# TensorE's last round behind its loop, and the first expert pair's weight slots given back by halves

## The chip, the cores and the metric

One core of one Trainium2 chip. The time is device microseconds of one execution of the whole program, as a median of several; the kernel before takes 1419.26 us (three runs, 1418.47 to 1420.67).

## The reference

One decoder layer for 320 tokens (256 of a prompt, 64 of a sample group): a mixer (a state-space half and a linear-attention half), cross-attention, then a mixture of 32 experts, everything in float32 with width 1024. Nearly all of the weight bytes, and everything that this change touches, are in the experts:

```python
logits = x @ router_w + router_b
top_logit, top_e = lax.top_k(logits, TOP_K)      # 4 of 32
gate = jax.nn.softmax(top_logit)
# for the tokens of expert e:
h = xblk @ w_gu[e] + b_gu[e]                     # 1024 -> 2048
hg, hu = jnp.split(h, 2, axis=-1)
act = (clip(hu, -7, 7) + 1) * min(hg, 7) * sigmoid(1.702 * min(hg, 7))
y[token] += gate * (act @ w_down[e] + b_down[e]) # 1024 -> 1024
```

The reference gathers rows in blocks; the kernel may do it otherwise as long as the sums agree. After the experts come a residual addition and one RMSNorm.

## The kernel before, in words

The program is written by hand for five engines, each with an instruction stream of its own, tied by semaphores. The mixer and the attention take the first 470 us. Then come the experts, two at a time: one pass over a pair uses the upper 64 columns of TensorE's array for the one expert and the lower 64 for the other, so there are 16 pairs (`it` = 0 to 15), each for at most CAP = 64 tokens of an expert.

**A pair on TensorE** (`expert`, line 1165): the gate-up bias (`start_bias`), four blocks of 32 matmuls over the gate-up weights (j = 0 to 3, line 1194), the gathering of the next pair's token rows (line 1117), transposes, two blocks of 32 matmuls over the down weights (d = 0 and 1, line 1243), and a scatter of the results to the tokens (line 1263) that VectorE adds up (line 2242). For pair 0 (`first=True`) the scatter is not run at the pair's end; it is returned as a function and run inside pair 1, as `pending`, behind its block j = 0. The last pair (`last_pair`, line 1270) ends in the final norm instead of a scatter.

**The weights of a pair** are 12 loads of 2048 KB by SyncE's DMA queue: n = 0 to 7 for gate-up (two a block j, one for each expert of the pair), n = 8 to 11 for down (two a block d). They go round a ring of 8 slots (`slot_of`), but for load 8 of pair 0, which has a place of its own (`HOME`). A slot is free when TensorE has ended the block that reads it; SyncE waits for that before it issues the next load into it. The signals are `load_used` (after j = 0, 1, 2 and after d = 0), `psum_full[3]` (after j = 3) and `psum_full[4]` (after d = 1). So SyncE always issues loads in pairs of two: 9 and 10 of pair 0 after its j = 0, load 11 and load 0 of pair 1 after its j = 1 (`first_last_loads`), then pair 1's in `second_pair`, then `load_pair` in a loop. TensorE waits for a load's landing on `load_full` of its slot (`loaded`, line 1153).

**The order of pairs** is the same on every engine and is written in `all_passes` (line 429). For TensorE: pairs 0 and 1 straight (`first_two`), then a hardware loop of six passes of two pairs each (pairs 2 to 13), then `If(most > CAP)`, whose body repeats everything for experts with more than 64 tokens, and behind it pairs 14 and 15, the last round. With these inputs no expert has more than 64 tokens, so the body, which holds four pairs' worth of TensorE code, is jumped over.

Of the kernel before, what the change touches and what calls it, by code (L numbers as in the profile page):

```python
# [28 lines left out]
P = 128  # L29
# [18 lines left out]
CAP = 64  # L48
PASSES = T // CAP
# [36 lines left out]
CHUNK = 2048  # L86
# [26 lines left out]
ROUNDS = NP // 2  # L113
LOADS = SLOTS // 2 + 2
# [48 lines left out]
YB, HOME_LOAD, GFIN = HOME, 8, HG  # L163
assert _w.at <= RX and HTOK >= SMWO + SMW["router_w"][1] and BIAS >= MEMT
LOAD_AT = [EXTRA_AT[EXTRA.index(n)] if c is None else CHUNK * min(EXPERT_SLOT[c:c + 2]) for n, c in enumerate(LOAD_CHUNKS)]
# [131 lines left out]
def build(nc, a, o):  # L297

    with ExitStack() as ctx:
# [5 lines left out]
        def S(name):  # L305
            if name not in sems:
                sems[name] = ctx.enter_context(nc.semaphore(name))
            return sems[name]

        psum_full = [S(f"psum_full{i}") for i in range(8)]  # L310
        psum_free = [S(f"psum_free{i}") for i in range(8)]
        ring_full = [S(f"ring_full{i}") for i in range(SLOTS)]
        load_full = [S(f"extra_full{n}") if c is None else ring_full[EXPERT_SLOT[c]] for n, c in enumerate(LOAD_CHUNKS)]
        dense_loads = [0 if c is None else USES[EXPERT_SLOT[c]] for c in LOAD_CHUNKS]

        def view(at, *shape, lo=0, hi=P):
            n = int(np.prod(shape))
            v = BIG[lo:hi, at:at + n]
            names = "abcd"[:len(shape)]
            if len(shape) == 1:  # L320
                return v
            return v.rearrange(f"p ({' '.join(names)}) -> p {' '.join(names)}", **dict(zip(names, shape)))
# [103 lines left out]

            return eng.value_load(most_i32[0:1, 1:2], min_val=0, max_val=(PASSES - 1) * ROUNDS) + (ROUNDS - 1)

        def all_passes(eng, expert, last_pair, next_pass=None, first=None):

            def two(r, e, last=False):
                expert(r * 2, e * 2, r, 0)
                (last_pair if last else expert)(r * 2 + 1, e * 2 + 1, r, 1)

            if first:
                first()
            most = most_tokens(eng)
            final = last_round(eng)
            with eng.Fori(1 if first else 0, ROUNDS - 1) as e:
                two(e, e)  # L440
            with eng.If(most > CAP):
                with eng.Fori(1, PASSES) as p:
                    with eng.If(most > p * CAP):
                        two(p * ROUNDS - 1, ROUNDS - 1)
                        if next_pass:
                            next_pass(p)
                        with eng.Fori(0, ROUNDS - 1) as e:
                            two(p * ROUNDS + e, e)
            two(final, ROUNDS - 1, last=True)


# [39 lines left out]
        def nth(bank, use, it, back=0):  # L491

            ahead, each = PAIR_USES[bank]
            return it * each + (BANK_USES[bank] + ahead + USE[bank].index(use) + 1 - back * each)
# [5 lines left out]
        def slot_of(n, odd, first=False):  # L500

            return divmod(2 * 6 * odd + n - (0 if first and n < HOME_LOAD else 1), LOADS)

        block = ctx.enter_context(nc.Block())


        @block.sync
        def _(sp):
# [22 lines left out]
            def load_halves(e):  # L531

                for half in range(2):
                    for n in (10, 11):
                        rows = a["w_down"][e * 2 + n % 2, 4 * P:8 * P, :].rearrange("(p i) n -> p (i n)", i=4)
                        at = LOAD_AT[slot_of(n, 1)[1]] + half * CHUNK
                        sp.dma_start(view(at, CHUNK), rows[:, half * CHUNK:(half + 1) * CHUNK]).then_inc(S(f"last_half{half}"), 16)

            def load(n, e, odd, first=False):

                j, one = n // 2, e * 2 + n % 2
                src = a["w_gu"][one, j * 2 * P:(j + 1) * 2 * P, :].rearrange("(p i) n -> p (i n)", i=2) if j < 4 else \
                    a["w_down"][one, (j - 4) * 4 * P:(j - 3) * 4 * P, :].rearrange("(p i) n -> p (i n)", i=4)
                if first and n == HOME_LOAD:
                    to, full = HOME, S("home_full")
                else:
                    at = slot_of(n, odd, first)[1]
                    to, full = LOAD_AT[at], load_full[at]
                sp.dma_start(view(to, 2 * CHUNK), src).then_inc(full, 16)

            def last_loads(it, e, odd, last=False):

                for n in range(8, 12):
                    if n % 2 == 0:
                        sp.wait_ge(S("load_used"), it * 4 + (n - 8) // 2 + 1)
                    if last and n >= 10:
                        load_halves(e)
                        return
                    load(n, e, odd)

            def first_last_loads():

                for n in range(HOME_LOAD + 1, 12):
                    if n % 2:
                        sp.wait_ge(S("load_used"), (n - HOME_LOAD - 1) // 2 + 1)
                    load(n, 0, 0, first=True)

            for n, c in enumerate(LOAD_CHUNKS):
                if n == EXTRA[0]:
# [17 lines left out]

            def second_pair():

                for n in range(8):  # L590
                    if n == 1:
                        sp.wait_ge(S("load_used"), 3)
                    elif n == 3:
                        sp.wait_ge(psum_full[3], nth(3, "up", 0))
                    elif n == 5:
                        sp.wait_ge(S("load_used"), 4)
                    elif n == 6:
                        sp.wait_ge(psum_full[4], nth(4, "down", 0))
                    load(n, 1, 1)
                last_loads(1, 1, 1)  # L600

            def load_pair(it, e, odd, last=False):
# [18 lines left out]
            most = most_tokens(sp)  # L621
            final = last_round(sp)
# [28 lines left out]
        def _(pe):  # L651
# [44 lines left out]
            for k in range(KT):  # L696
                pe.wait_ge(S("xg"), k + 1)
                last = mm(b[:, 0:T], w[:, 0, k, :], xg[:, k, :], start=(k == 0), stop=(k == KT - 1))
# [235 lines left out]
            for job in RWKV_ORDER:  # L934
                kind, i = job[:-1], int(job[-1]) if job[-1].isdigit() else None
# [72 lines left out]
            for h in range(MH):  # L1008
                b = start_job(f"sp{h}")
                for t in range(2):  # L1010
                    for i in range(2):
                        last = mm(b[:, t * NM:(t + 1) * NM], qT[:, 2 * h + i, t * P:(t + 1) * P], mkT[:, 2 * h + i, :],
                                  start=(i == 0), stop=(i == 1))
# [138 lines left out]
            def loaded(n, r, odd, first=False):  # L1152

                if first and n == HOME_LOAD:
                    pe.wait_ge(S("home_full"), 16)
                    return HOME
                nth_use, at = slot_of(n, odd, first)
                pe.wait_ge(load_full[at], r * 48 + 16 * (dense_loads[at] + nth_use + 1))
                return LOAD_AT[at]

            def expert(it, e, r, odd, first=False, pending=None):
# [18 lines left out]
                for j in range(4):  # L1180
                    w = [view(loaded(2 * j + s, r, odd, first), 2, 2 * FF) for s in range(2)]
                    if first and j == 1:
                        stored(pe, "th21")
                        gather(1)
                    if first and j == 2:
                        pe.wait_ge(psum_free[6], ahead(6, "rows"))
                    order = [(k, n) for k in range(2) for n in range(4)] if j < 3 else [(0, 0), (0, 2), (1, 0), (1, 2), (0, 1), (0, 3), (1, 1), (1, 3)]
                    for k, n in order:
                        if first and (j, k, n) == (1, 1, 0):
                            pe.wait_ge(psum_free[6], ahead(6, "gather"))  # L1190
                            gathered(1)
                        end = (j, k) == (3, 1)
                        for s, part in sides:
                            last = mm(ps[n][part, :], xte[:, 2 * j + k, part], w[s][:, k, n * 512:n * 512 + 512], start=False, stop=end)  # L1194
                        if end:
                            last.then_inc(psum_full[n], 1)
                    if j < 3:
                        last.then_inc(S("load_used"), 1)
                    if pending and j == 0:
                        pending()  # L1200

                if first:
# [31 lines left out]
                pe.wait_ge(psum_free[7], nth(7, "act", it))  # L1234
                for d in range(2):
                    w = [view(loaded(8 + 2 * d + s, r, odd, first), 4, D) for s in range(2)]
                    order = [(i, h) for i in range(4) for h in range(2)] if d == 0 else [(i, h) for h in range(2) for i in range(4)]
                    if d:
                        pe.wait_ge(psum_free[5], nth(5, "act", it))
                    for i, h in order:  # L1240
                        end, bank = (d, i) == (1, 3), (7, 4)[h]
                        for s, part in sides:
                            last = mm(ps[bank][part, :], actT[:, 4 * d + i, part], w[s][:, i, h * 512:h * 512 + 512], start=(d == 0 and i == 0), stop=end)  # L1243
                        if end:
                            last.then_inc(psum_full[bank], 1)
                    if d == 0:
                        last.then_inc(S("load_used"), 1)
                def scatter():
# [97 lines left out]
                    last = mm(ps[2][part, 0:1], con("ident64"), row_sq[:, 3:4], start=True, stop=True)  # L1346
                last.then_inc(S("y_both"), 1)

            all_passes(pe, expert, last_pair, first=first_two)


        @block.scalar
# [1034 lines left out]
```

## Time and profile before

| what | value |
|---|---|
| median of the runs | 1419.26 us (1418.47 to 1420.67) |
| the profiled execution's own time | 1419.81 us |
| its span, first to last instruction | 1418.0 us |
| TensorE (PE) busy | 1346.4 us, 95% |
| VectorE (DVE) / ScalarE (ACT) busy | 440.4 / 260.4 us |
| moved by DMA | 471.84 MB, 333 GB/s over the span |
| experts' loads | 128 of gate-up and 62 of down with 2048 KB, 4 of down with 1024 KB |

The spans of all rows count from the first instruction. "issue" in a row is time in which the engine waited for nothing that the profile shows. TensorE works through a queue of its own: its sequencer, which takes branches and waits, runs a little ahead of the matmuls.

### The profile page before, as it was taken

To read this page: it belongs to the slowest core of one execution; us is meant where nothing else is said; L and a number is where in the kernel's file an instruction comes from. 1 tells how busy PE (TensorE), PEld (TensorE's weight loads), DVE (VectorE), ACT (ScalarE), POOL (GpSimd) and SP (SyncE) were. 2 spreads that over 40 slices of the span, in tenths; PEclk is the share of its full clock that TensorE was granted. 3 is DMA by queue.
4 is the path that set the end of the run, shared out by engine and by line. 5 is a ranking of instruction groups with operands and counts; after the bars stand their busy time and mean duration, and the time that the engine had idled before them with its cause. 6 is when DMAs were issued, how large, how long until landed. Compare 5 with 4: busy or idle time off the path is not lost.

```text
span 1418.0 us, 21208 instructions
## 1 busy us (share of the span) xinstructions
PE 1346.4 (95%) x8649; PEld 688.3 (49%) x8649; DVE 440.4 (31%) x880; ACT 260.4 (18%) x487; POOL 57.7 (4%) x111
## 2 busy tenths in 40 slices
PE   8989999999989999999999999889999898997997
PEld 5667789876656433433433434334343343332342
DVE  5998864451212313112211221112111131111112
ACT  4253512232231220110110201101011020010102
POOL 4361000000000000000000000000000000000000
PEclk9999999999999999999999999999999999998999
DMA  8961311038396699999999999999999999999992
GB/s 334 205 123 60 120 68 62 33 124 362 142 404 276 257 395 403 425 427 428 428 429 428 428 428 429 428 428 428 428 428 428 429 428 428 428 428 422 427 424 109
DMA packets 43336, 471.84 MB, mean 333 GB/s; under 512 B 4993, under 2 KB 10369, under 8 KB 11521
## 3 DMA queue, kind: packets, MB, share of 16 engines
q1 hardware_dynamic: 37264, 461.42, 78.3%
q10 hardware_dynamic: 6000, 9.41, 3.5%
q8 instruction: 52, 0.85, 0.3%
q14 instruction: 20, 0.16, 0.0%
HBM read 465.33 MB, written 5.48 MB: 332 GB/s over the span
## 4 chain that ended last, share of the span: by engine, by line
PE 73%; DMA 19%; DVE 4%; issue 2%; ACT 1%; SPq 0%; ACTq 0%; DVEq 0%
DMA big<-in_w_gu 18%; PE bank L1194 17%; PE bank L1243 15%; PE bank L685 10%; PE bank L1117 5%; PE bank L838 4%; PE bank L984 2%; PE bank L771 2%; PE bank L1307 2%; PE bank L1263 2%; PE bank L1124 1%; PE bank L1219 1%; PE bank L1292 1%; PE bank L849 1%; PE bank L1131 1%
## 5 line engine op out<-in xcount | busy, mean ns | idle before, releaser
L1194 PE MATMUL bank<-big 128*64 128x512 f32 x1920 | 426.9, 602 | 28.8 <-DMA big<-in_w_gu 28.7
L1194 PEld LDWEIGHTS bank<-big 128*64 128x64 f32 x1920 | 143.7, 138 | 309.0 <-issue 297.2
L1243 PE MATMUL bank<-big 128*64 128x512 f32 x960 | 209.4, 594 | 0.0
L685 PE MATMUL bank<-big 128*128 128x320 f32 (+1 forms) x688 | 187.0, 428 | 2.3 <-ACT big L1521 1.3
L685 PEld LDWEIGHTS bank<-big 128*128 128x128 f32 x688 | 129.0, 190 | 56.6 <-issue 6.0
L2242 DVE TENSOR_TENSOR big<-big,bank 128x320 f32<-128x320 f32 x120 | 58.6, 488 | 304.1 <-PE bank L1263 298.8
L2228 DVE TENSOR_SCALAR big<-bank 128x512 f32<-128x512 f32 x32 | 22.2, 693 | 396.6 <-PE bank L1194 366.4
L1243 PEld LDWEIGHTS bank<-big 128*64 128x64 f32 x960 | 70.0, 137 | 128.1 <-issue 126.4
L1590 ACT ACTIVATE big<-big 128x512 f32<-128x512 f32 x30 | 18.8, 627 | 454.0 <-DVE big L2228 454.0
L1358 ACT ACTIVATE big<-bank 128x320 f32<-128x320 f32 (+3 forms) x122 | 53.3, 437 | 196.2 <-PE bank L685 38.9
L1117 PE MATMUL bank<-big 128*128 128x512 f32 x192 | 85.4, 593 | 1.4 <-DVE big L2176 1.4
L1263 PE MATMUL bank<-big 128*128 128x320 f32 x240 | 68.9, 439 | 0.0
L1263 PEld LDWEIGHTS bank<-big 128*128 128x128 f32 x240 | 44.1, 189 | 28.9 <-issue 12.2
L1117 PEld LDWEIGHTS bank<-big 128*128 128x128 f32 x192 | 35.0, 189 | 40.2 <-issue 40.2
L838 PE MATMUL bank<-big 64*64 64x64 f32 x1632 | 50.7, 218 | 2.3 <-issue 1.4
L1608 ACT ACTIVATE big<-bank 128x512 f32<-128x512 f32 x30 | 18.0, 600 | 189.8 <-PE bank L1243 189.8
L838 PEld LDWEIGHTS bank<-big 64*64 64x64 f32 x1632 | 49.1, 134 | 5.3 <-issue 5.1
L984 PE MATMUL bank<-big 128*128 128x320 f32 x128 | 34.7, 431 | 0.0
L1573 ACT ACTIVATE big<-bank 128x512 f32<-128x512 f32 x32 | 19.1, 599 | 63.6 <-PE bank L1117 63.6
L1131 PE MATMUL bank<-big 32*128 32x512 f32 x128 | 19.2, 670 | 11.2 <-issue 11.2
L984 PEld LDWEIGHTS bank<-big 128*128 128x128 f32 x128 | 24.2, 189 | 10.3
L771 PE MATMUL bank<-big 128*128 128x256 f32 x128 | 29.0, 382 | 0.0
(398 smaller groups left out, 1089.1 us busy)
## 6 DMA issues: line engine op xcount, KB each, us to landing
big<-in_w_gu SPq DMA_DIRECT2D x128, 2048.0 KB, 25.1
big<-in_w_down SPq DMA_DIRECT2D x62, 2048.0 KB, 22.3
big<-in_dense SPq DMA_DIRECT2D x47, 1024.0 KB, 9.0
big<-u_windows ACTq DMA_DIRECT2D x32, 160.0 KB, 12.0
big<-in_w_down SPq DMA_DIRECT2D x4, 1024.0 KB, 15.2
big<-in_smw SPq DMA_DIRECT2D x1, 1408.0 KB, 19.6
big<-in_xT SPq DMA_DIRECT2D x2, 640.0 KB, 4.6
big<-in_consts SPq DMA_DIRECT2D x1, 1028.5 KB, 14.7
```

The source lines that it names most:

```text
L685: last = mm(b[:, 0:n], w[:, k, :], src[:, k, :], start=(k == 0), stop=(k == kt - 1))
L771: last = mm(b[:, 0:256], memT[:, k, t * P:(t + 1) * P], w[:, k, :], start=(k == 0), stop=(k == KT - 1))
L838: last = mm(b[h, c * CH:(c + 1) * CH], lhs[h, i, c, :], rhs(h, c), start=True, stop=True)
L984: last = mm(b[:, 0:T], w[:, k, :], mix[:, k, :], start=(k == 0), stop=(k == KT - 1))
L1117: last = mm(ps[5 + h][:, :], sel[:, t, :], htok[:, t, h * 512:h * 512 + 512], start=(t == 0), stop=(t == TT - 1))
L1131: mm(ps[n][:, :], biasrow[row, :], bias[row, :], start=True, stop=False)
L1194: last = mm(ps[n][part, :], xte[:, 2 * j + k, part], w[s][:, k, n * 512:n * 512 + 512], start=False, stop=end)
L1243: last = mm(ps[bank][part, :], actT[:, 4 * d + i, part], w[s][:, i, h * 512:h * 512 + 512], start=(d == 0 and i == 0), stop=end)
L1263: mm(ps[bank][:, 0:T], yb[:, n * P:(n + 1) * P], gtt, start=not first, stop=True).then_inc(psum_full[bank], 1)
L1307: last = mm(ps[n][part, :], xte[:, 2 * j + k, part], w[s][:, k, n * 512:n * 512 + 512], start=False, stop=end)
L1358: step.read_out(af(dst, b[:, 0:T] if src is None else src(b), ACT.Identity), job)
L2242: tt(xT[:, i, :], xT[:, i, :], ps[bank][:, 0:T], add).then_inc(psum_free[bank], 1)
```

## The change

Three edits, all in the experts:

1. `all_passes` gets `in_line`, set for TensorE alone. The last round is then the body of `If(most < CAP + 1)`, which stands behind the loop; the repeated passes and a second copy of the last round are its `Else`. The other engines keep the old order.
2. In pairs 0 and 1 six loads (9, 10, 11 of pair 0; 0, 6, 7 of pair 1) are issued as two halves of 1024 KB each, by `load_half`. TensorE signals a new semaphore `half_used` when it has used the first half of a block: in pair 0 at the middle of j = 0, of j = 1 and of d = 1. For the last of these the order of the down matmuls of pair 0's d = 1 becomes the order that d = 0 has (row index outside, bank inside). A slot's landing then counts twice 16, which `halved` and `twice` put right in `loaded`.
3. Pair 0's scatter runs behind block j = 1 of pair 1 and not behind j = 0.

```diff
+        def further_passes(eng, most, two, next_pass=None):
+            with eng.Fori(1, PASSES) as p:
+                with eng.If(most > p * CAP):
+                    two(p * ROUNDS - 1, ROUNDS - 1)
...
             with eng.Fori(1 if first else 0, ROUNDS - 1) as e:
                 two(e, e)
+            if in_line:
+                with eng.If(most < CAP + 1):
+                    two(ROUNDS - 1, ROUNDS - 1, last=True)
+                with eng.Else():
+                    further_passes(eng, most, two, next_pass)
+                    two(final, ROUNDS - 1, last=True)
+                return
...
+            def load_half(half, n, e, odd):
+                j, one = n // 2, e * 2 + n % 2
...
+                at = slot_of(n, odd)[1]
+                sp.dma_start(view(LOAD_AT[at] + half * CHUNK, CHUNK), src[:, half * CHUNK:(half + 1) * CHUNK]).then_inc(load_full[at], 16)
...
             def first_last_loads():
-                for n in range(HOME_LOAD + 1, 12):
-                    if n % 2:
-                        sp.wait_ge(S("load_used"), (n - HOME_LOAD - 1) // 2 + 1)
-                    load(n, 0, 0, first=True)
+                for j in range(2):
+                    for half, used in enumerate(("half_used", "load_used")):
+                        sp.wait_ge(S(used), j + 1)
+                        if j == 0:
+                            load_half(half, 9, 0, 0)
+                            load_half(half, 10, 0, 0)
+                        else:
+                            load_half(half, 11, 0, 0)
+                            load_half(half, 0, 1, 1)
...
             def second_pair():
-                for n in range(8):
+                for n in range(1, 6):
...
-                    elif n == 6:
-                        sp.wait_ge(psum_full[4], nth(4, "down", 0))
                     load(n, 1, 1)
+                sp.wait_ge(S("half_used"), 3)
+                load_half(0, 6, 1, 1)
+                load_half(0, 7, 1, 1)
+                sp.wait_ge(psum_full[4], nth(4, "down", 0))
+                load_half(1, 6, 1, 1)
+                load_half(1, 7, 1, 1)
                 last_loads(1, 1, 1)
...
+                        if first and j < 2 and (k, n) == (0, 3):
+                            last.then_inc(S("half_used"), 1)
...
-                    if pending and j == 0:
+                    if pending and j == 1:
                         pending()
...
-                    order = [(i, h) for i in range(4) for h in range(2)] if d == 0 else [(i, h) for h in range(2) for i in range(4)]
+                    order = [(i, h) for i in range(4) for h in range(2)] if d == 0 or first else [(i, h) for h in range(2) for i in range(4)]
...
+                        if first and (d, i, h) == (1, 1, 1):
+                            last.then_inc(S("half_used"), 1)
...
-            all_passes(pe, expert, last_pair, first=first_two)
+            all_passes(pe, expert, last_pair, first=first_two, in_line=True)
```

## Rows read from the trace of the kernel before

**Rows 1.** The page: span, and DMA busy in tenths in 40 slices

```profile
span 1418.0 us, 21208 instructions
DMA  8961311038396699999999999999999999999992
```

**Rows 2.** Waits of PE: us in total, times, longest us

```profile
PE bank L1194 <- DMA big<-in_w_gu: 28.7, 15, 2.8
PE bank L1131 <- issue: 11.2, 2, 10.6
```

**Rows 3.** Chain of waits, 1236 to 1330 us: start us, us, what

```profile
1280.77 4.50 PE bank L1263 x16
1285.27 10.60 issue
1295.87 2.09 PE bank L1131 x8
1297.96 28.22 PE bank L1194 x128
```

**Rows 4.** Windows, 760:1240 and 1285:1296: busy by engine, granted clock, DMA share, GB/s

```profile
760.00:1240.00 480.00, 454.73 (x2022) 181.12 (x2018) 87.84 (x160) 52.69 (x92) 0.00 (x0) 0.99 1.01 428
1285.00:1296.00 11.00, 0.40 (x6) 0.14 (x4) 2.04 (x5) 0.00 (x0) 0.00 (x0) 0.68 1.00 421
```

**Rows 5.** Chain, 640 to 702 us: pair 3, end of a loop pass

```profile
645.39 1.07 PE bank L1131 x8
646.46 27.63 PE bank L1194 x128
...
695.52 4.50 PE bank L1263 x16
700.03 1.07 PE bank L1131 x8
```

**Rows 6.** DMA queues, 701 to 1284 us (all): packets, MB, share of 16 engines

```profile
q1 hardware_dynamic: 17136, 249.57, 100.6%
q14 instruction: 1, 0.01, 0.0%
```

**Rows 7.** DMA queues, 1284.5 to 1300 us

```profile
q8 instruction: 2, 0.03, 0.9%
```

**Rows 8.** Load issued at 1281.17 (pair 14, n = 7): KB, us to landing

```profile
big<-in_w_gu SPq DMA_DIRECT2D x1, 2048.0 KB, 28.2
```

**Rows 9.** Timeline of PE, 1239 to 1300 us: start, us, idle before

```profile
1240.66 7.09 PE L1194 MATMUL bank<-big 128*64 128x512 f32 x32 [0.86 <-DMA big<-in_w_gu]
1250.55 8.78 PE L1194 MATMUL bank<-big 128*64 128x512 f32 x32 [2.79 <-DMA big<-in_w_gu]
```

**Rows 10.** Last half load, issued at 1370.61: KB, us to landing

```profile
big<-in_w_down SPq DMA_DIRECT2D x1, 1024.0 KB, 18.5
```

**Rows 11.** Chain, 1372 to 1420 us: last down block, last norm

```profile
1391.89 13.90 PE bank L1292 x64
1405.79 4.86 PE bank L1342 x12
```

**Rows 12.** Windows, 470:480, 520:530 and 550:560

```profile
470.00:480.00 10.00, 9.90 (x51) 3.94 (x51) 4.45 (x19) 1.20 (x2) 0.00 (x0) 1.00 0.06 12
520.00:530.00 10.00, 10.00 (x52) 3.15 (x50) 0.00 (x0) 1.20 (x2) 0.00 (x0) 1.00 0.94 347
550.00:560.00 10.00, 10.00 (x50) 3.34 (x46) 0.05 (x1) 0.00 (x0) 0.00 (x0) 1.00 0.89 347
```

**Rows 13.** Timeline of PE, 472 to 545 us: block j = 0 of pair 0

```profile
473.62 7.09 PE L1194 MATMUL bank<-big 128*64 128x512 f32 x32
```

**Rows 14.** Load issued at 480.75 (pair 0, n = 9): us to landing

```profile
big<-in_w_down SPq DMA_DIRECT2D x1, 2048.0 KB, 7.7
```

**Rows 15.** Load issued at 578.92 (pair 2, n = 4)

```profile
big<-in_w_gu SPq DMA_DIRECT2D x1, 2048.0 KB, 9.8
```

**Rows 16.** Load issued at 599.03 (pair 2, n = 8)

```profile
big<-in_w_down SPq DMA_DIRECT2D x1, 2048.0 KB, 9.3
```

**Rows 17.** Timeline of DVE, 530 to 566 us: pair 0's sums, pair 1's activation

```profile
541.85 2.10 DVE L2242 TENSOR_TENSOR big<-big,bank 128x320 f32<-128x320 f32 x4 [1.63 <-PE bank L1263]
559.95 0.69 DVE L2228 TENSOR_SCALAR big<-bank 128x512 f32<-128x512 f32 x1 [14.18 <-PE bank L1194]
```

More of the change, by code:

```diff
@@ L427, in last_round, with all_passes @@
             return eng.value_load(most_i32[0:1, 1:2], min_val=0, max_val=(PASSES - 1) * ROUNDS) + (ROUNDS - 1)
-        def all_passes(eng, expert, last_pair, next_pass=None, first=None):
+        def further_passes(eng, most, two, next_pass=None):
+            with eng.Fori(1, PASSES) as p:
+                with eng.If(most > p * CAP):
+                    two(p * ROUNDS - 1, ROUNDS - 1)
+                    if next_pass:
+                        next_pass(p)
+                    with eng.Fori(0, ROUNDS - 1) as e:
+                        two(p * ROUNDS + e, e)
+        def all_passes(eng, expert, last_pair, next_pass=None, first=None, in_line=False):
             def two(r, e, last=False):
@@ L440, in all_passes @@
                 two(e, e)
-            with eng.If(most > CAP):
[L442 to L448, printed above, removed]
+            if in_line:
[5 more added lines that the diff above has]
+                return
+            with eng.If(most > CAP):
+                further_passes(eng, most, two, next_pass)
             two(final, ROUNDS - 1, last=True)
@@ L502, in slot_of @@
             return divmod(2 * 6 * odd + n - (0 if first and n < HOME_LOAD else 1), LOADS)
+        halved = [0] * LOADS
+        for n in (9, 10, 11, 12, 18, 19):
+            halved[(n - 1) % LOADS] += 1
         block = ctx.enter_context(nc.Block())
@@ L537, in load_halves @@
                         sp.dma_start(view(at, CHUNK), rows[:, half * CHUNK:(half + 1) * CHUNK]).then_inc(S(f"last_half{half}"), 16)
+            def load_half(half, n, e, odd):
+                j, one = n // 2, e * 2 + n % 2
+                src = a["w_gu"][one, j * 2 * P:(j + 1) * 2 * P, :].rearrange("(p i) n -> p (i n)", i=2) if j < 4 else \
+                    a["w_down"][one, (j - 4) * 4 * P:(j - 3) * 4 * P, :].rearrange("(p i) n -> p (i n)", i=4)
+                at = slot_of(n, odd)[1]
+                sp.dma_start(view(LOAD_AT[at] + half * CHUNK, CHUNK), src[:, half * CHUNK:(half + 1) * CHUNK]).then_inc(load_full[at], 16)
             def load(n, e, odd, first=False):
@@ L1157, in loaded @@
                 nth_use, at = slot_of(n, odd, first)
-                pe.wait_ge(load_full[at], r * 48 + 16 * (dense_loads[at] + nth_use + 1))
+                twice = int(n > HOME_LOAD) if first else halved[at]
+                pe.wait_ge(load_full[at], r * 48 + 16 * (dense_loads[at] + nth_use + 1 + twice))
                 return LOAD_AT[at]
```

## The prediction, made before the changed kernel was run

> **What bounds the kernel now.** I read the page first [rows 1]: in the 40 slices DMA is at nine tenths or more from slice 16 (570 us) almost to the end. The windows say how hard: from 760 to 1240 us the queue runs at share 1.01 and 428 GB/s, so one load of 2048 KB (2.097 MB) takes 4.9 us, and a pair of 12 loads 58.8 us [rows 4]. A pair that waits for nothing takes TensorE 54.6 us (645.39 to 700.03) [rows 5]. So the loads are the slower side by 4.2 us a pair, once TensorE has used up its lead. The waits of PE agree: 15 waits for gate-up loads, 28.7 us, none over 2.8 [rows 2]. The other large entry there is a single one: 10.6 us of "issue" in front of a line L1131, the bias of a pair. The chain of waits puts it in its place [rows 3]: pair 13, the last of the loop, ends at 1285.27, then nothing runs for 10.60 us, then pair 14 begins. DMA went on meanwhile at 421 GB/s [rows 4].
>
> So three regimes follow one another: to about 570 us slots are given back too slowly and the queue runs dry now and then; from about 760 to 1285 the loads set the pace; after the 10.6 us TensorE is behind its loads and waits for none of them any more, so that it alone sets the end. The loads' lead there shows in the last half load: issued at 1370.61, landed 18.5 us later at 1389.1 [rows 10], while TensorE starts the last down blocks only at 1391.89 and needs that half after three quarters of 13.90 us, at 1402.3 [rows 11].
>
> **Edit 1, the last round behind the loop.** What are the 10.6 us? At the end of pair 3 the loop jumps back, and pair 4's bias begins at the moment the scatter ends (695.52 + 4.50 = 700.02; next 700.03) [rows 5]. From 701 to 1284 us the queue list has no entry of q8 [rows 6], the queue whose packets are instructions; in the 15.5 us around the gap it has two packets [rows 7]. So during the loop TensorE's code lies at hand, and the jump over the `If` body (four pairs' code) has to fetch what it lands on, twice. The gap has a second price. [...] From the end of pair 13 to the end of j = 3 it is 1297.96 + 28.22 - 1285.27 = 40.9 us, undisturbed 28.7; the jump costs 12.2 us.
>
> The change puts pair 14 where the loop falls through, in the code that follows in sequence. I take the gap as 0 (bounds: 0 as at the jump back, 10.6 as now). Then what is late next are the loads. TensorE ends the bias and three blocks at 1285.27 + 1.07 + 20.7 = 1307.0; j = 3 needs load 7, issued at 1281.17 and landed 28.2 us later, at 1309.4 [rows 8]. The queue is full, so that time stays. TensorE waits some 2.4 us, and j = 3 then takes 7.1 or 8.8 us: both stand in the rows, the longer one behind a wait of 2.79 us [rows 9]. I take 7.1, a block at the full clock: end 1316.5 against 1326.2, so **9.7 us** are gained (8.0 with the longer block). Everything behind moves with it if its loads are there: loads 8 to 11 of pair 14 and all of pair 15's go on landing every 4.9 us. The last one lands at 1389.1, wanted then at 1402.3 - 10.7 = 1391.6; it still leaves 2.5 us, so the cover holds but is thin. The two orders of waiting for `last_half` don't change. SyncE, VectorE and ScalarE keep their jumps: their next work for pair 14 comes after j = 3, which covers them.
>
> **Edit 2, halves.** In pair 0 the first expert loads that need slots wait for the end of j = 0; between 470 and 480 us DMA is at 0.06 [rows 12]. That block takes 7.09 us [rows 13], so its half frees both slots 3.5 us sooner and the queue starts that much sooner. In 520 to 530 and 550 to 560 us the shares are 0.94 and 0.89 [rows 12]: 0.6 + 1.1 = 1.7 us idle, in front of loads 6 and 7 and of 10 and 11 of pair 1. The half of d = 1 and edit 3 bring these forward. Together 5.2 us of DMA time. But they can't be kept. The issues of later loads hang on blocks of TensorE, which waits for no load there and so doesn't move; and a load that finds the queue empty lands 7.7 us after its issue [rows 14]. So behind an issue with an unmoved time a landing can come forward by no more than what it takes now less 7.7. At 578.92 that is 9.8 - 7.7 = 2.1 us [rows 15], at 599.03 it is 9.3 - 7.7 = 1.6 us [rows 16], and afterwards TensorE's pace (4.2 us a pair quicker) opens a growing lead. The smallest decides: 0 to 1.6 us. I take **1.0 us**, nearer to the upper end, because the queue will come close to empty at three or four places, where the trace now loses parts of a microsecond. It passes on one to one: from 760 us all landings set the pace, and load 7 at 1309.4 is one of them.
>
> Twelve half loads in place of six whole ones put six more issues on SyncE, which waits most of the time; nothing behind them is hurried. SyncE now waits for `half_used` ahead of `load_used` and of `psum_full[4]`; behind each wait stand only loads for slots that are freed at or after that time. The new order in d = 1 costs nothing: both banks end by the same last matmul, and only the copy of the first moves back some 3.5 us, into time that pair 0's scatter leaves free.
>
> **Edit 3, the scatter 7 us later.** For TensorE a change of order, 0 us. VectorE's sums of pair 0 end at 543.95 now, and its next work for pair 1's activation starts at 559.95 after an idle time of 14.18 us [rows 17]; 7.1 us later still fits. If the cover were gone, the overhang would be paid once, and early, where TensorE still has its lead.
>
> **Sum.** 9.7 + 1.0 = 10.7 us. The profiled execution: span 1418.0 - 10.7 = 1407.3. Its own time was 1419.81, or 1.81 us beyond the span, and it lies 0.55 us above the median of 1419.26. From the median: **1408.6 us**.
>
> **Rivals.**
> - *One fetch stays.* The fall-through may still need one of the two packets: half of 10.6, 5.3 us. Then TensorE ends j = 3 at 1285.27 + 5.3 + 28.7 = 1319.3, behind load 7, and gains 6.9; with 1.0 that is 1411.4. For it: two packets are seen, not one. Against: there is none at the loop's back edge.
> - *The jump moves to the end.* The new body ends with a jump over the `Else`, some four pairs' code and the second last round. TensorE's last block ends at 1405.79 + 4.86 = 1410.65, the span at 1418.0 [rows 1, 11], so 7.3 us of the jump are covered by the last norm and its store. A jump of 10.6 overhangs 3.3 us: 1411.9. [...] Against an overhang: by then no load competes with the fetch.
> - *The gap belongs to the loop's exit,* not to the jump: it stays, only the front's 1.0 us is left: 1418.3. For it: before and after the exit the profile shows no branch of TensorE by itself, so the two can't be told apart. Against: what follows the loop lies next in sequence.
> - *Slower: the loop loses its code.* If the new layout made every jump back fetch as the present exit does, each of five jumps costs 12.2 us. A pass is then 2 x 54.6 + 12.2 = 121.4 us, more than the loads' 2 x 58.8 = 117.6, so TensorE sets the pace (it would from 8.4 us a jump). Six passes from 590.7 (700.03 - 2 x 54.6 = 590.8 within rounding) end at 590.7 + 655.2 + 61 = 1306.9 in place of 1285.3, j = 3 of pair 14 at 1335.6 in place of 1326.2: 9.4 later, 1428.7. Against it: the body is not changed, and rows 6 show it at hand.
>
> **How the numbers follow.** Forecast 0.75; one fetch 0.09; jump at the end 0.05; gap stays 0.07; slower 0.04. The forecast's own range is 1407.7 (1.6 at the front) to 1411.3 (nothing at the front, and the longer block at 8.0). Taking in the first two rivals and leaving the last two out, I give 1407.2 to 1413.0, with a little below for a block or a landing earlier than worked out. Under 0.2% (2.8 us) this kernel's measurement can't tell from no change: faster 0.75 + 0.09 + 0.05 = 0.89, same 0.07, slower 0.04.
>
> **What would show it.** Edit 1: the chain's "issue" ahead of pair 14's L1131 under 1 us, no q8 packets within 5 us of the loop's end, and a wait of pair 14's j = 3 for a gate-up load. Edit 2: the load of pair 2, n = 8, landing about 7.7 to 8.5 us after its issue, and in the windows a DMA share near 1 from 480 us. Edit 3: L1263 behind the second block of pair 1, and L2228 still at 560. The prediction is wrong if that "issue" is above 2 us, if pair 14 waits for loads longer than 3 us in all, or if PE's last instruction comes less than 5 us before the span's end.

## The result, and the profile after

The changed kernel takes 1411.84 us in the median of 8 runs (1410.02 to 1417.11); the kernel before, run beside it and earlier, 1421.24 us in 8 runs (1418.38 to 1424.1). The ratio is 0.9944, 95% interval 0.9928 to 0.9960: faster by 8.0 us (5.7 to 10.2), where 10.7 were forecast; the two medians lie 9.4 us apart, inside the same interval. The profiled execution took 1410.16 us against 1419.81, 9.65 less. Runs of one and the same kernel differ by up to 7 us here and by up to 8.4 us in the experiments, far more than the three runs before the prediction showed.

The page of the changed kernel, span and DMA by slices, answers to [rows 1]:

```profile
span 1408.4 us, 21205 instructions
DMA  8971311038496799999999999999999999999995
```

Its waits of PE (us in total, times, longest us) answer to [rows 2]. There is one more wait for gate-up loads, and the entry of 10.6 us is gone. Under it stands the q8 entry of the queue list from 1282.5 to 1287.5 us, the first 5 us behind the loop: one instruction packet comes there, and TensorE does not wait for it.

```profile
PE bank L1227 <- DMA big<-in_w_gu: 30.6, 16, 2.7
...
q8 instruction: 1, 0.02, 1.5%
```

The timeline of PE around the end of the loop (start, us, idle before) answers to [rows 3]: pair 13's scatter (L1300), pair 14's bias (L1163) without a pause, its four blocks (L1227), the last two behind waits for their loads.

```profile
1278.00 4.58 PE L1300 MATMUL bank<-big 128*128 128x320 f32 x16
1282.50 1.14 PE L1163 MATMUL bank<-big 32*128 32x512 f32 x8
1283.57 13.96 PE L1227 MATMUL bank<-big 128*64 128x512 f32 x64
1298.49 7.11 PE L1227 MATMUL bank<-big 128*64 128x512 f32 x32 [0.96 <-DMA big<-in_w_gu]
1308.30 7.09 PE L1227 MATMUL bank<-big 128*64 128x512 f32 x32 [2.70 <-DMA big<-in_w_gu]
```

The chain of the changed kernel over the same stretch shows what holds j = 3: load 7, issued at 1278.47, landed at 1308.16 [rows 8 for before].

```profile
1278.47 29.69 DMA big<-in_w_gu
1308.16 0.14 issue
1308.30 7.09 PE bank L1227 x32
```

At the end something is lost. The chain of the changed kernel's last down block and last norm ([rows 11] before):

```profile
1381.08 13.90 PE bank L1329 x64
1394.97 4.85 PE bank L1379 x12
```

TensorE ends its last matmuls 10.8 us earlier (1399.82 against 1410.65), the span ends 9.6 earlier. The queues of the changed kernel from 1399 us on (packets, MB, share), and under them its last store, issued at 1404.36 (KB, us to landing):

```profile
q1 hardware_dynamic: 448, 1.31, 39.0%
q8 instruction: 2, 0.03, 1.4%
...
out_y<-big SPq DMA_DIRECT2D x1, 128.0 KB, 3.5
```

In the kernel before, the queue list from 1410 us to the end has no q8, and the last store, issued at 1415.18, lands sooner:

```profile
q1 hardware_dynamic: 448, 1.31, 45.7%
...
out_y<-big SPq DMA_DIRECT2D x1, 128.0 KB, 2.4
```

SyncE's last wait (L679, 2.9 us) is for that landing (1407.9, the span ends 0.5 us later; before 1417.6 and 0.4), so what it loses is the end's: from TensorE's last matmul to the end it is 8.4 us, before 7.2. Of the two instruction packets one comes between 1400 and 1401 us, the other between 1405 and 1406, beside that last store.

In the windows of the front, DMA starts earlier (0.26 where it was 0.06) and 550 to 560 us is full; 520 to 530 us, however, is emptier than before [rows 12]:

```profile
470.00:480.00 10.00, 9.90 (x52) 3.88 (x52) 3.73 (x18) 1.20 (x2) 0.00 (x0) 1.00 0.26 77
520.00:530.00 10.00, 10.00 (x50) 3.13 (x48) 0.00 (x0) 1.20 (x2) 0.00 (x0) 1.00 0.85 331
550.00:560.00 10.00, 10.00 (x50) 3.38 (x48) 2.04 (x5) 0.11 (x1) 0.00 (x0) 1.00 0.99 400
```

The load that I named as the cap, pair 2's n = 8, now issued at 598.25, answers to [rows 16]:

```profile
big<-in_w_down SPq DMA_DIRECT2D x1, 2048.0 KB, 8.1
```

VectorE's rows answer to [rows 17]: the sums end later, the activation starts as before, the idle time between is 7.29 us instead of 14.18.

```profile
547.94 2.10 DVE L2279 TENSOR_TENSOR big<-big,bank 128x320 f32<-128x320 f32 x4 [1.63 <-PE bank L1300]
559.16 0.69 DVE L2265 TENSOR_SCALAR big<-bank 128x512 f32<-128x512 f32 x1 [7.29 <-PE bank L1227]
```

### The profile page after: what moved, and what is told of

Read it like the earlier page. It is cut to its first block, busy times and chain, and to the rows that moved or that the text cites. A ratio compares the mean times of both kernels' runs of the same rounds, so it can differ in the third digit from the quotient of the medians.

```text
span 1408.4 us, 21205 instructions
## 1 busy us (share of the span) xinstructions
PE 1347.1 (96%) x8649; PEld 692.2 (49%) x8649; DVE 441.4 (31%) x880; ACT 260.0 (18%) x487; POOL 57.6 (4%) x111
## 4 chain that ended last, share of the span: by engine, by line
PE 72%; DMA 21%; DVE 4%; issue 1%; ACT 1%; SPq 0%; ACTq 0%; DVEq 0%
DMA big<-in_w_gu 20%; PE bank L1227 15%; PE bank L1278 15%; PE bank L717 10%; PE bank L1149 6%; PE bank L870 4%; PE bank L1016 2%; PE bank L803 2%; PE bank L1344 2%; PE bank L1300 2%; PE bank L1156 1%; PE bank L1254 1%; PE bank L1329 1%; PE bank L881 1%; PE bank L1317 1%
## 5 line engine op out<-in xcount | busy, mean ns | idle before, releaser
L1227 PE MATMUL bank<-big 128*64 128x512 f32 x1920 | 426.5, 601 | 30.7 <-DMA big<-in_w_gu 30.6
L1227 PEld LDWEIGHTS bank<-big 128*64 128x64 f32 x1920 | 143.7, 138 | 309.7 <-issue 291.8
L1278 PE MATMUL bank<-big 128*64 128x512 f32 x960 | 209.4, 593 | 0.0
L1300 PE MATMUL bank<-big 128*128 128x320 f32 x240 | 68.9, 439 | 0.0
L1300 PEld LDWEIGHTS bank<-big 128*128 128x128 f32 x240 | 44.1, 189 | 28.9 <-issue 12.2
L1344 PE MATMUL bank<-big 128*64 128x512 f32 x128 | 28.3, 594 | 0.0
## 6 DMA issues: line engine op xcount, KB each, us to landing
big<-in_smw SPq DMA_DIRECT2D x1, 1408.0 KB, 19.7
```

Of the source, the lines that this page charges most:

```text
L1300: mm(ps[bank][:, 0:T], yb[:, n * P:(n + 1) * P], gtt, start=not first, stop=True).then_inc(psum_full[bank], 1)
```

## The experiments

One thing has to be taken out before traces are compared. Pair 0's first block begins anywhere from 472.3 to 477.7 us in the twelve traces, though nothing ahead of it was changed. So the table counts from that block (the first row of pair 0 in each timeline of PE; the landing is load 7's issue plus its time to landing). All numbers are us.

| kernel | pair 0 begins | gap ahead of pair 14 | load 7 of pair 14 lands | its j = 3 takes | PE ends | from there to the end | total |
|---|---|---|---|---|---|---|---|
| before | 473.6 | 10.60 | 835.7 | no wait | 937.2 | 7.2 | 944.4 |
| changed | 472.9 | 0 | 835.3 | 7.09 | 927.2 | 8.4 | 935.5 |
| e1, edit 1 alone | 472.3 | 0 | 835.9 | 8.78 | 929.4 | 8.5 | 937.9 |
| e2, edits 2 and 3 alone | 475.7 | 5.46 | 835.6 | no wait | 930.7 | 7.2 | 937.9 |
| e3, no Else | 477.7 | 0 | 836.4 | 8.79 | 930.0 | 7.2 | 937.2 |
| e4, less to load early | 473.4 | 0 | 835.4 | 8.78 | 929.0 | 8.3 | 937.2 |
| e5, before with padding | 474.3 | 5.47 | 835.6 | no wait | 930.8 | 7.2 | 938.0 |
| e6, changed, exit announced | 475.0 | 0 | 835.7 | 8.78 | 929.3 | 7.2 | 936.5 |
| e7, edits 2 and 3, jump announced | 472.8 | 0 | 835.0 | 8.78 | 928.6 | 7.2 | 935.8 |
| e8, less to load late | 474.9 | 0 | 830.1 | no wait | 922.7 | 8.6 | 931.3 |
| e9, before, jump announced | 473.4 | 0 | 835.7 | 8.78 | 929.3 | 7.2 | 936.5 |
| e10, as e7 | 476.4 | 0 | 836.9 | 8.76 | 930.5 | 7.2 | 937.7 |

**e1, edit 1 alone.** The kernel before with the new `all_passes`:

```diff
-            all_passes(pe, expert, last_pair, first=first_two)
+            all_passes(pe, expert, last_pair, first=first_two, in_line=True)
```

> Edit 1 alone: TensorE's last round behind the loop, loads whole and the scatter where it was. Theory (the gap of 10.6 us is the whole gain, the loads take back part of it, and the jump at the end costs a little): no issue time ahead of pair 14, a wait of some 1 to 3 us for the loads of its j = 3, TensorE's last instruction 9.5 to 10 us earlier than before; 1.2 us lost behind it, because two instruction packets run beside the last stores; 8.5 us faster than before in all. Rival (the halves carry part of the gain): clearly less, under 6 us.

Median 1413.67 us of 5 runs, ratio 0.9944 (0.9931 to 0.9957), the ratio of the whole change. As expected but for one number: TensorE ends 7.8 us earlier and not 9.5 to 10, because block j = 3 took 8.78 us behind its wait. The granted clock was 0.81 on the mean of that block; in the changed kernel's block of 7.09 us it was 1.00. The chain of e1, and the window of that block:

```profile
1277.82 30.32 DMA big<-in_w_gu
1308.14 0.14 issue
1308.27 8.78 PE bank L1205 x32
...
1308.27:1317.05 8.78, 8.78 (x33) 3.19 (x34) 3.47 (x5) 0.63 (x1) 0.00 (x0) 0.81 1.00 425
```

**e2, edits 2 and 3 alone.** The changed kernel without `in_line=True`.

> Edits 2 and 3 alone, TensorE's last round where it was before. Theory (an issue at 599 us that the edits don't move caps what the early loads can give): the gap of 10.6 us stays, loads up to pair 2 land 2 to 4 us earlier, but load 7 of pair 14 only 0.2 to 1.2 us, and the time falls by as much, 0.4 us, which can't be told from none. Rival of the prediction: 1.0 us. Rival (saved queue time comes off the end in full): 3 to 5 us faster.

A miss: median 1415.62 us of 6 runs, ratio 0.9955 (0.9938 to 0.9972), some 6.4 us faster. But not by its loads: load 7 of pair 14 lands at 835.6, as before. The gap has halved, and neither edit names that code. The chain of e2:

```profile
1281.00 4.50 PE bank L1300 x16
1285.50 5.46 issue
1290.96 2.09 PE bank L1163 x8
```

So a new theory: each 16 KB block of code that isn't at hand (q8's 52 packets on the page of the kernel before are 0.85 MB, 16 KB each) costs some 5 us, and before, the last round happened to begin a few instructions ahead of the end of such a block, so that it needed two. Edits 2 and 3 alter TensorE's waits, and with them, I take it, the number of instructions ahead of that place.

**e3, no Else.** The `If` and `Else` of TensorE replaced by the last round alone.

```diff
-                with eng.If(most < CAP + 1):
-                    two(ROUNDS - 1, ROUNDS - 1, last=True)
-                with eng.Else():
...
+                two(ROUNDS - 1, ROUNDS - 1, last=True)
```

> The changed kernel with the Else of TensorE taken out (it then could not do experts with more than 64 tokens, of which these inputs have none), so TensorE has no jump at its end. Theory (the jump's instruction packets delay the last stores): no instruction packet of 16 KB after the last norm has begun, the last store lands about 2.4 us after its issue and not 3.5, and the time is 1.2 us less than that of the changed kernel, 10.6 us less than before. Rival (the late landing is chance, or the store's own): as the changed kernel, 9.5 us less than before.

From TensorE's end to the span's end it is 7.2 us, as before the change; no instruction packet runs beside the stores, and they are as quick as before (2.7 and 2.4 us, before 2.6 and 2.3). Median 1412.84 of 5 runs, ratio 0.9931 (0.9918 to 0.9944). By ratio that is 1.8 us below the changed kernel, with overlapping intervals, so the 1.2 us rest on the traces. The queues of e3 from 1405 us to the end:

```profile
q1 hardware_dynamic: 448, 1.31, 36.5%
...
out_y<-big SPq DMA_DIRECT2D x2, 512.0 KB, 2.7
out_y<-big SPq DMA_DIRECT2D x2, 128.0 KB, 2.4
```

**e4, less to load early.** Loads 10 and 11 of pair 1 move only their first half; the second half of these weights is left out:

```diff
-                last_loads(1, 1, 1)
+                last_loads(1, 1, 1, short=True)
```

> The changed kernel in which loads 10 and 11 of pair 1 move only their first half (the second half of these down weights is left out), so the queue has 2 MB or 4.9 us less to do before 560 us. Theory (issues that hang on TensorE's blocks cap the front): the queue stands idle 5 us longer between 550 and 600 us, load 8 of pair 2 lands no more than 0.4 us earlier, and the time is within 0.5 us of the changed kernel's. Rival (the loads set the pace from the start, so queue time saved anywhere comes off the end): 4.9 us faster than the changed kernel.

The queue stands idle instead, 0.59 busy where the changed kernel has 0.99; the load capped by its issue (pair 2, n = 8) lands no earlier at all (134.9 us behind pair 0's first block, changed 133.5, before 134.7), load 7 of pair 14 at 835.4. Median 1413.94 of 4 runs, ratio 0.9952 (0.9936 to 0.9969), if anything above the changed kernel; in the trace it is 1.7 us longer, which is its j = 3 at 8.78 us. Queue time saved there was worth nothing. The window of e4:

```profile
550.00:560.00 10.00, 10.00 (x49) 3.42 (x50) 2.13 (x6) 0.00 (x0) 0.00 (x0) 1.00 0.59 220
```

**e5, before with padding.** Eight matmuls put into the body that is jumped over:

```diff
             with eng.If(most > CAP):
+                if pad:
+                    pad()
                 with eng.Fori(1, PASSES) as p:
```

`pad` is `start_bias`.

> The kernel before with eight more matmuls and their weight loads put into the If body that is jumped over, so nothing that runs is changed, only where in its 16 KB block the last round's code begins. Theory (the gap is one instruction fetch of some 5 us for every block that must be at hand, and the kernel before has two because the last round began a few instructions ahead of a block's end): the gap ahead of pair 14 is 5 to 6 us, its first instruction packet is followed by no second stall, TensorE's end and the time come 5 to 6.5 us earlier (ratio 0.995 to 0.9965). Rival (the edits 2 and 3 that shortened the gap in the run with them alone did it by their loads): 10.6 us as before, ratio 1.

The theory from e2 holds. Nothing that runs was changed, and the gap falls from 10.60 to 5.47 us, TensorE's end by 6.4, the median to 1415.10 us of 7 runs, ratio 0.9967 (0.9954 to 0.9979). Of the 6.4 us, 1.7 are not the padding's: pair 13's j = 3 took 8.78 us in the trace of the kernel before and 7.09 in this one (and in e2's). The 4.7 that are left are also what the runs' ratio gives. The chain of e5:

```profile
1279.71 4.50 PE bank L1265 x16
1284.22 5.47 issue
1289.69 2.09 PE bank L1133 x8
```

In the gap the queue list has one instruction packet; a second comes between 1289.7 and 1296 us, when TensorE is working again. So both kernels fetch two blocks here, and what differs is whether TensorE has to wait for the second. The two windows of e5's queue list:

```profile
q8 instruction: 1, 0.02, 1.2%
...
q8 instruction: 1, 0.02, 1.1%
```

The sequencer's own rows show both waits one by one (ns of one, shortest, median and longest; start of the first and the last, us). In the kernel before, the jump (L441) begins at 1283.9, 1.4 us before the scatter's matmuls end (1285.27): the sequencer is that much ahead of them. It takes 6.0 us. Behind it the sequencer runs through the first instructions of pair 14 (the last of L1170 at 1290.3) and stops again, between two that stand next to each other: that of L1173 begins at 1295.8.

```profile
L441 PEldq COMPARE_BRANCH  x1: 6011/6011/6011, 1283.9 to 1283.9; - x1
L1170 PEldq ALU_OP  x33: 32/32/42, 590.3 to 1290.3; - x33
L1173 PEldq ALU_OP  x7: 32/32/32, 590.6 to 1295.8; - x7
```

In e5 the jump takes as long, and the same two instructions follow each other within 0.1 us:

```profile
L441 PEldq COMPARE_BRANCH  x1: 6207/6207/6207, 1282.9 to 1282.9; - x1
```

**e6, the exit announced.** The changed kernel, with a prefetch hint in the last pair for the jump over the `Else`:

```diff
+                with nc.body("one_pass", valid_engines=[eng.engine]):
                     two(ROUNDS - 1, ROUNDS - 1, last=True)
+                    eng.br("passes_end").branch_hint(exit_hint[0])
...
+                if not exit_hint:
+                    exit_hint.append(pe.mark_branch_hint_location())
                 activations(0)
```

> [...]
```profile
L1371 PEldq BRANCH_PREFETCH_HINT  x1: 55/55/55, 1377.3 to 1377.3; - x1
L457 PEldq COMPARE_BRANCH  x1: 329/329/329, 1403.9 to 1403.9; - x1
L452 PEldq COMPARE_BRANCH  x2: 78/1838/3599, 1281.3 to 1399.6; - x2
...
q8 instruction: 1, 0.02, 3.2%
```

**e7, the jump announced.** Edits 2 and 3, one copy of the last round, behind the `If` body as before, and a hint at the start of every pass:

```diff
             with eng.Fori(1 if first else 0, ROUNDS - 1) as e:
+                if in_line:
+                    skip_hint = eng.mark_branch_hint_location()
                 two(e, e)
...
+                eng.br_lt(most, CAP + 1, on_true="last_round", on_false="more_passes").branch_hint(skip_hint)
```

> Edits 2 and 3 with the old order of TensorE's code (one copy of the last round, behind the If body), but the jump over that body announced by a hint at the start of each pass of the loop. Theory (a jump costs only where its target isn't at hand): the gap ahead of pair 14 falls to under 1 us, there is no jump at the end (7.2 us from TensorE's last matmul to the end), so 1.2 us less than the changed kernel, ratio 0.9935. Rival 1 (the hint isn't taken up, or only for the first block): a gap of 5 to 10.6 us, ratio 0.9955 to 1. Rival 2 (the hint pushes the loop's own code out): stalls at every pass, slower than before.

No gap, 7.2 us at the end, and no q8 packet from 702 to 1283 us, so the hint doesn't push the loop's code out. The last of the six hints runs at 1165.3 us, the jump at 1280.9, 115.6 us later (e9 117.3, e10 115.6); the jump itself takes 0.37 us, in e9 and e10 too. Median 1409.33 of 4 runs, ratio 0.9918 (0.9903 to 0.9932), the best of all versions that do the whole computation; with its second run below (0.9932) its lead over the changed kernel stays within the intervals. The timeline of e7:

```profile
1277.64 4.58 PE L1303 MATMUL bank<-big 128*128 128x320 f32 x16
1282.15 1.14 PE L1166 MATMUL bank<-big 32*128 32x512 f32 x8
```

**e8, less to load late.** Loads 2 and 3 of pair 14 move only their first half; the second half of these weights is left out:

```diff
-                load_pair(r * 2, e * 2, 0)
+                load_pair(r * 2, e * 2, 0, short=last)
```

> The changed kernel in which loads 2 and 3 of pair 14 move only their first half (the second half of these gate-up weights is left out): 4.9 us less for the queue, as in the run that left out as much in pair 1, but where the loads set the pace. Theory (once TensorE waits for loads, queue time comes off one to one until its waits in pair 14 are gone): load 7 of pair 14 lands 4.9 us earlier, no wait of pair 14 over 0.5 us is left, and TensorE's end comes 3.7 us earlier, up to 5.4 where the block behind that wait ran at the lower clock. Rival (TensorE alone sets the end after the loop): no change.

The same bytes as in e4, and now they count: load 7 lands at 830.1 (835.3 in the changed kernel), pair 14 waits for nothing, TensorE ends 4.5 us earlier than in the changed kernel and 6.3 earlier than in e4. Median 1408.69 of 4 runs, ratio 0.9911 (0.9891 to 0.9931). The chain of e8:

```profile
1284.19 1.07 PE bank L1164 x8
1285.26 27.63 PE bank L1228 x128
1312.89 0.48 PE bank L1243 x3
```

**e9 and e10, the hint without and with edits 2 and 3.** e9 is the kernel before with e7's hint; e10 is e7 once more.

> The kernel before with the hint for its jump over the If body and nothing else: whole loads, the scatter where it was. Run beside the same with edits 2 and 3, so that the gap is 0 in both and the code's place no longer tells them apart. Theory (edits 2 and 3 give at most 0.4 us, because TensorE's unmoved blocks hold the later issues): gap under 1 us, 944.4 - 8 = 936.4 us from pair 0's first block to the span's end, within 0.5 us of the run with both, ratio 0.9915 to 0.9935. Rival (the halves are worth what the run with them alone showed beyond its shorter gap, 1 us or more): over 1 us slower than the run with both.

> The best version so far once more (edits 2 and 3, and the hint for the jump over the If body), beside the hint alone. Theory: as in its first run, ratio 0.991 to 0.993, no gap ahead of pair 14, 7.2 us from TensorE's last matmul to the end, and load 7 of pair 14 landing 0 to 0.5 us earlier, counted from pair 0's first block, than in the run with the hint alone. Rival: 1 us or more earlier.

e9: median 1414.52 of 5 runs, ratio 0.9945 (0.9932 to 0.9957). e10: 1412.03 of 6, ratio 0.9932 (0.9918 to 0.9946). The ratio of e9 is above the 0.9915 to 0.9935 that were expected. In the trace e10 is even 1.2 us longer than e9, its load 7 lands 1.2 later, where at most 0.5 either way was expected. Over all traces with whole loads (before, e1, e5, e9) load 7 lands at 835.73 on the mean, over those with halves (changed, e2, e3, e6, e7, e10) at 835.84. A gain of edits 2 and 3 isn't to be seen there. The runs leave room for 1 to 2 us (0.9945 against 0.9932, 0.9967 in e5 against 0.9955 in e2, none between e1 and the whole change), each inside overlapping intervals. The first run of e7 lies 3.8 us below e9 (0.9918 against 0.9945), but beside other runs of the kernel before, and their traces differ by less than 1 us. That much stays open.

## Why the prediction was right or wrong

**What failed, in short.** The mechanism of edit 1 held; three sizes did not. The end was priced at nothing, and the exit jump cost 1.2 us there. The front was given 1.0 us, and 0.4 came in the profiled run, nothing on the mean of the traces. The block behind the wait was taken at 7.1 us and took 8.8 in seven of eight kernels. By one of the prediction's own signs it counts as wrong: pair 14 waits for loads 3.66 us in all, and 3 was the bound. Two further signs did not come true as written: an instruction packet does come within 5 us of the loop's end (nothing waits for it), and DMA is at 0.85 from 520 to 530 us.

**The gap and what is late next: right.** Pair 14 begins at once, and j = 3 waits for load 7 as worked out: 1309.4 was its landing in the sum, with 1.0 from the front 1308.4; it was 1308.16. That closeness is partly luck, since 0.8 of the 1.2 us come from an earlier start of pair 0. PE waits 0.96 + 2.70 us there, more than the 2.4 worked out, since pair 13's own j = 3 ran at the full clock in this execution (7.09 us; before 8.78, [rows 9]) and TensorE came that much earlier. By e8, where that wait is gone and TensorE ends 4.5 us earlier, it is what the gain of edit 1 stops at.

**The block behind the wait: right in the profiled run, mis-sized for the others.** I took 7.1 us for j = 3 and kept 8.8 as the bound. The profiled run of the change has 7.09; of the other seven kernels with that wait, every one has 8.76 to 8.79. Against 9.7 us the usual term is 8.0. What decides between the two is not shown: of all 117 blocks behind a wait of 2.1 to 2.8 us in the twelve traces 56 took 8.6 to 8.8 us, the other 61 took 7.1.

**Why the gap was 10.6: half right.** "Has to fetch what it lands on, twice" is what rows 7 showed, but I took the two for the price of such a jump. With one wait the gap is 5.46 us (e2, e5); the second came from where the last round lay in its block. That the gap is the jump's and not the loop's exit, my third rival, e5 and e7 settle: padding inside the body that is jumped over halves it, and a hint for that jump alone takes it away. Of the 12.2 us that I put on the jump 10.6 are the gap; 1.0 is the bias behind it, 2.09 us and not 1.07 at a granted clock of 0.50 (1.00 over pair 4's), and 0.6 the four blocks, 28.22 and not 27.63 at 0.98. The prediction's "the profile shows no branch of TensorE by itself" was wrong: the row of L441 has it with 6.0 us, and could have settled this rival beforehand. The first rival and the slower one didn't happen: in-line code waited for no fetch (gap 0 in the changed kernel, e1 and e3), and the loop kept its code (no q8 packet from 702 to 1282 us in the changed kernel).

**The front, 1.0 us: wrong in size.** It was 0.4 in the profiled run (835.7 to 835.3), and on the mean of the traces nothing. That there is a cap was right: e4 shows that even 4.9 us less of transfers ahead of pair 2's n = 8 bring nothing. What failed is the 1.0 us that I took under it. In the profiled run this load landed 8.1 us after its issue, inside the 7.7 to 8.5 that I named, but that was luck: in the seven kernels with halves and pair 1's weights whole it took 8.1 to 8.4 us in three (changed, e7, e8) and 9.1 to 9.6 in four (e2, e3, e6, e10), against 9.3 before. The step "it passes on one to one" failed in the profiled run as well: of the 1.2 us that this load gained (134.7 to 133.5), 0.4 were left at load 7. These landings scatter by more than I wanted to gain, and why is open.

**The end, priced at nothing: wrong.** I asked of the exit jump only when TensorE would be through, found 7.3 us of cover and made an overhang a rival of 0.05. The cover held: the jump took 3.3 to 3.6 us (with loads in the queue 6.0 to 6.2, in the kernel before, e2 and e5), less than the 7.3. It cost 1.2 us in another way: its instruction packets run beside the last stores, and the last one lands 3.5 us after its issue and not 2.4. In all four kernels that have an unannounced jump there (changed, e1, e4, e8) the end lies 8.3 to 8.6 us behind TensorE's; in the eight others 7.2. That this jump fetches and stalls, as rows 3 and 7 let me expect, came true (two packets, 3.6 us in the changed kernel); what it cost here wasn't TensorE's stall.

**The sum.** Profiled: 9.6 at j = 3 of pair 14, plus 0.4 from the front, less 1.2 at the end, is 8.8 from pair 0's first block (944.4 to 935.5, before rounding), and 0.8 came from a stage that wasn't changed (pair 0 begins at 472.9 and not 473.6). With the usual block of 8.8 us it is 7.1, and 1.7 less again if the kernel before had run pair 13's j = 3 at the full clock, as nine of the twelve traces did. The runs' 8.0 (5.7 to 10.2) doesn't tell these apart. So direction and mechanism held, the median lies in the range, and the forecast of 10.7 was some 2.7 too large, from three terms: up to 1.7 for the clock, 0.6 to 1.0 for the front, 1.2 for the end. The range's lower end was a slip: 1419.26 - 9.7 - 1.6 is 1408.0 and not 1407.7.

## What to carry to other kernels

A single large "issue" behind a loop can be a fetch of code, as it was here: the jump's own row and the instruction packets beside it tell. Before restructuring try a prefetch hint, which got the same time here without a second copy of the code (0.9945 for e9, 0.9944 for e1), or a few instructions of padding, which got somewhat more than half of it (0.9967 for e5). Before you value an earlier transfer, find the next issue that hangs on an unmoved block of another engine; its time to landing, less that behind an empty queue, is my estimate of the most that can be kept (9.3 less 7.7 us here; the 4.9 us less of transfers in e4 brought nothing). A jump moved to where its engine has nothing left to do still fetched here, two packets beside the stores that everybody waits for, and the end came 1.2 us later.

## What the runs showed of the hardware that I had not expected

- A jump to code not at hand cost TensorE 5.46 and 5.47 us with the load queue full (e2, e5), 10.60 where a second wait followed a few instructions behind the target (before), and no gap with a hint 115.6 to 117.3 us ahead (e7, e9, e10). The jump itself took 6.0 to 6.2 us, at the program's end 3.3 to 3.6, with a hint 0.3 to 0.4.
- Behind waits of 2.2 to 2.8 us in pair 14 seven of nine blocks of 32 matmuls took 8.76 to 8.79 us instead of 7.09 (the two others: the changed kernel's j = 3, and e10's j = 2 behind 2.43 us); in all pairs it is 56 of 117. The gap of 10.6 us had hidden this price.
- The unchanged first 470 us vary by 5.4 us between executions (472.3 to 477.7), which sets what runs of this program can tell.
